# One loop over both token tiles in the expert stage of a decoder layer, with the tile addressed by a register

## The edit

The two loops of ScalarE and VectorE over pairs of heads (three and two passes on VectorE, four and two on ScalarE) become one of six. On VectorE the tile in it is a register, `i // 4`. The adds address `h` by it; the dots read `mt_rows[:, 0, :]` always, and each pass first copies the rows of its tile there (a copy of tile 0 onto itself in passes 1 to 3). Pair 4, which stood by itself, is in the loop. `finish(0)` and ScalarE's `out_squares(0)` move into the last pair, ahead of the adds of head 14, and the output rows of tile t are written to and stored from `mt_rows[:, 1 - t, :]`. The instructions of GpSimd and TensorE stay as they were.

```diff
--- before.py
+++ after.py
@@ -308,6 +308,7 @@
         routed, passed = sem("routed"), sem("passed")
         gates_ready, activated = sem("gates_ready"), sem("activated")
         rows_landed = [sem(f"rows_landed{n}") for n in range(ROWS)]
+        rows_ready = sem("rows_ready")
         dotted, weighted, diagonal = sem("dotted"), sem("weighted"), sem("diagonal")
         combined, summed, added = sem("combined"), sem("summed"), sem("added")
 
@@ -445,7 +446,7 @@
             for n in range(2 * T):
                 t, a = n // 2, n % 2 * D // 2
                 sp.wait_ge(normed, n + 1)
-                sp.dma_start(out[t * P:(t + 1) * P, a:a + D // 2], mt_rows[:, t, a:a + D // 2]).then_inc(out_landed, 16)
+                sp.dma_start(out[t * P:(t + 1) * P, a:a + D // 2], mt_rows[:, 1 - t, a:a + D // 2]).then_inc(out_landed, 16)
             sp.wait_ge(out_landed, 16 * 2 * T)
 
 
@@ -789,7 +790,7 @@
                     stage(head_no + 2)
 
             head_pair(0)
-            with act.Fori(1, heads // 4 + 1) as i:
+            with act.Fori(1, heads // 2 - 1) as i:
                 head_pair(i)
 
             def out_squares(t):
@@ -801,12 +802,10 @@
                 ins.then_inc(squares, 1)
                 root_of(N_OUT + t, 1)
 
-            out_squares(0)
-            with act.Fori(heads // 4 + 1, heads // 2 - 1) as i:
-                head_pair(i)
             gelu(heads - 2)
             diagonals(heads - 2)
             gates(heads - 1, 1)
+            out_squares(0)
             gelu(heads - 1)
             diagonals(heads - 1)
 
@@ -1156,11 +1155,14 @@
             for kind, j in AFTER_PQ:
                 step(kind, j)
 
-            def dots(head, t):
+            def token(of, t):
+                return of[:, t, :] if isinstance(t, int) else of.rearrange("p t n -> p (t n)")[:, bass.ds(t * D, D)]
+
+            def dots(head):
 
                 for k in range(TOPK):
                     dve.wait_ge(rows_landed[k], 32 * head + 16)
-                    dve.tensor_tensor_reduce(expert_rows[:, SLOTS[k], :], expert_rows[:, SLOTS[k], :], mt_rows[:, t, :], 1.0, 0.0,
+                    dve.tensor_tensor_reduce(expert_rows[:, SLOTS[k], :], expert_rows[:, SLOTS[k], :], mt_rows[:, 0, :], 1.0, 0.0,
                                              ALU.mult, ALU.add, act_in[:, k:k + 1]).then_inc(dotted, 1)
 
             def weights(head, parity):
@@ -1180,23 +1182,8 @@
                     dve.wait_ge(rows_landed[k], 32 * head + 32)
                     if not isinstance(head, int) or head or k > ON_PE:
                         dve.wait_ge(added, head * ON_PE + k - ON_PE)
-                    dve.scalar_tensor_tensor(out=h[:, t, :], in0=expert_rows[:, SLOTS[k], :], scalar=weight[:, k:k + 1],
-                                             in1=h[:, t, :], op0=ALU.mult, op1=ALU.add).then_inc(added, 1)
-
-            def pair(i, t, last=False):
-                for parity in range(2):
-                    head_no = 2 * i + parity
-                    dots(head_no, t)
-                    if last and parity:
-                        dve.sem_clear(vec_route)
-                        r.n = 0
-                        weights(head_no, parity)
-                        adds(head_no, t)
-                    else:
-                        route_half(head_no + 1, 0)
-                        weights(head_no, parity)
-                        route_rest(head_no + 1, 1 - parity)
-                        adds(head_no, t)
+                    dve.scalar_tensor_tensor(out=token(h, t), in0=expert_rows[:, SLOTS[k], :], scalar=weight[:, k:k + 1],
+                                             in1=token(h, t), op0=ALU.mult, op1=ALU.add).then_inc(added, 1)
 
             def finish(t):
 
@@ -1214,17 +1201,35 @@
                 norm_of(N_OUT + t, [(1, D)])
                 dve.wait_ge(gain_landed, 32)
                 for a in range(0, D, D // 2):
-                    dve.scalar_tensor_tensor(out=mt_rows[:, t, a:a + D // 2], in0=h[:, t, a:a + D // 2],
+                    dve.scalar_tensor_tensor(out=mt_rows[:, 1 - t, a:a + D // 2], in0=h[:, t, a:a + D // 2],
                                              scalar=rstd[:, N_OUT + t:N_OUT + t + 1], in1=final_gain[:, a:a + D // 2],
                                              op0=ALU.mult, op1=ALU.mult).then_inc(normed, 1)
 
+            def pair(i, t, last=False):
+                if not isinstance(t, int):
+                    t = dve.snap(t)
+                    dve.wait_ge(dotted, i * 2 * TOPK)
+                    dve.tensor_copy(mt_rows[:, 0, :], token(mt_rows, t)).then_inc(rows_ready, 1)
+                    dve.wait_ge(rows_ready, i)
+                for parity in range(2):
+                    head_no = 2 * i + parity
+                    dots(head_no)
+                    if last and parity:
+                        dve.sem_clear(vec_route)
+                        r.n = 0
+                        weights(head_no, parity)
+                        adds(head_no, t)
+                    else:
+                        route_half(head_no + 1, 0)
+                        weights(head_no, parity)
+                        route_rest(head_no + 1, 1 - parity)
+                        if last:
+                            finish(0)
+                        adds(head_no, t)
+
             pair(0, 0)
-            with dve.Fori(1, heads // 4) as i:
-                pair(i, 0)
-            pair(heads // 4, 1)
-            finish(0)
-            with dve.Fori(heads // 4 + 1, heads // 2 - 1) as i:
-                pair(i, 1)
+            with dve.Fori(1, heads // 2 - 1) as i:
+                pair(i, i // (heads // 4))
             pair(heads // 2 - 1, 1, True)
             finish(1)
```

## The program it belongs to

```python
def peer(xn, w_pq, sub_keys1, sub_keys2, expert_u, expert_v):
    ...
    v1, i1 = lax.top_k(s1, PEER_TOPK)
    v2, i2 = lax.top_k(s2, PEER_TOPK)
    cand = (v1[..., :, None] + v2[..., None, :]).reshape(T, PEER_HEADS, PEER_TOPK * PEER_TOPK)
    ...
    top_s, pos = lax.top_k(cand, PEER_TOPK)
    eidx = jnp.take_along_axis(cidx, pos, axis=-1)
    gate = jax.nn.softmax(top_s, axis=-1)
    ...
    def one(args):
        x_c, e_c, g_c = args
        u = expert_u[e_c]
        a = jnp.einsum('td,thkd->thk', x_c, u).astype(jnp.float32)
        w = (g_c * jax.nn.gelu(a, approximate=False)).astype(x_c.dtype)
        return jnp.einsum('thk,thkd->td', w, expert_v[e_c])
...
h = h + peer(rms_norm(h, g_ffn[l]), ...)
return rms_norm(h, g_final)
```

## Baseline

| | before |
|---|---|
| median of 3 runs | 2124.26 us (2124.07 to 2124.86) |
| profiled execution, its own time | 2125.04 us |
| span of that execution | 2123.2 us |
| PE / PEld busy | 1322.5 us (62%) / 901.2 us (42%) |
| DVE busy | 1521.6 us (72%) |
| ACT busy | 507.7 us (24%) |
| POOL busy | 907.0 us (43%) |
| gathers (queue q0) | 73728 packets, 536.90 MB, 60.9% of 16 engines' span |
| dots on DVE, 256 of 128x2048 | 583.3 us, 2291 ns of one |
| adds on DVE, 128 of 128x2048 | 301.1 us, 2352 ns of one |

### Profiler output for the unedited kernel

How to read it: one execution, slowest core, us unless ns; L and a number is a source line. 1 busy time by engine, 2 the same in 40 slices (tenths; PEclk the granted TensorE clock), 3 DMA queues, 4 the chain that set the end, 5 groups by cost and what they waited for, 6 DMA issues and landing times.

```text
span 2123.2 us, 16327 instructions
## 1 busy us (share of the span) xinstructions
PE 1322.5 (62%) x5019; PEld 901.2 (42%) x5019; DVE 1521.6 (72%) x1919; ACT 507.7 (24%) x821; POOL 907.0 (43%) x539
## 2 busy tenths in 40 slices
PE   8999999999999999235405405415405415315415
PEld 6888888888877888112202202202202102102102
DVE  5666655566545565997797797797797797797795
ACT  6545444454533453201101101101101101101101
POOL 2000000000000002677686686686685586686781
PEclk9999999999999999677757657657757667667667
DMA  8665444455553558999999999999999999999997
GB/s 273 197 181 185 150 149 149 139 174 183 176 172 110 187 170 326 422 386 421 421 422 422 421 422 422 422 422 422 421 422 422 422 422 422 422 422 422 421 421 303
DMA packets 148975, 684.23 MB, mean 322 GB/s; under 512 B 12888, under 2 KB 15280, under 8 KB 82864
## 3 DMA queue, kind: packets, MB, share of 16 engines
q0 software_dynamic: 73728, 536.90, 60.9%
q1 hardware_dynamic: 74304, 144.20, 21.4%
q10 hardware_dynamic: 880, 2.32, 0.3%
HBM read 681.28 MB, written 2.10 MB: 322 GB/s over the span
## 4 chain that ended last, share of the span: by engine, by line
PE 48%; DMA 25%; POOL 11%; issue 10%; DVE 4%; ACT 1%; POOLq 0%; SPq 0%; DVEq 0%; ACTq 0%
DMA arena<-in_expert_v_dram,expert_id 12%; DMA arena<-in_expert_u_dram,expert_id 12%; POOL arena L510 11%; PE bank L1251 11%; PE bank L1253 11%; PE bank L1252 11%; PE bank L1440 9%; DVE arena L1163 2%; PE bank L1356 1%; DVE h L1183 1%; PE bank L1363 1%; PE bank L1374 1%; PE bank L1320 1%; DMA arena<-in_w_in_dram 1%; PE bank L1324 0%
## 5 line engine op out<-in xcount | busy, mean ns | idle before, releaser
L1440 PE MATMUL bank<-arena 128*128 128x512 f32 x1024 | 479.5, 632 | 770.8 <-ACT arena L776 770.8
L510 POOL DMA_INDIRECT arena<-in_expert_u_dram,expert_id x256 | 450.9, 1761 | 1056.5 <-issue 802.9
L1440 PEld LDWEIGHTS bank<-arena 128*128 128x128 f32 x1024 | 207.1, 204 | 1042.7 <-ACT arena L776 595.5
L1163 DVE CUSTOM_DVE_ANT_0 arena<-arena 128x2048 f32<-128x2048 f32 x256 | 583.3, 2291 | 38.2 <-DMA arena<-in_expert_u_dram,expert_id 37.3
L856 DVE TENSOR_TENSOR w_lo<-arena,w_hi 128x1024 fp32r<-128x1024 f32 (+1 forms) x266 | 322.9, 1215 | 317.7 <-ACT w_hi L565 316.6
L510 POOL DMA_INDIRECT arena<-in_expert_v_dram,expert_id x256 | 440.5, 1721 | 82.4 <-issue 77.4
L1183 DVE SCALAR_TENSOR_TENSOR h<-arena,h 128x2048 f32<-128x2048 f32 x128 | 301.1, 2352 | 175.4 <-DMA arena<-in_expert_v_dram,expert_id 162.3
L565 ACT CAST w_hi<-arena 128x1024 fp32r<-128x1024 f32 (+1 forms) x266 | 275.8, 1037 | 324.6 <-PE bank L1253 306.7
L1251 PE MATMUL bank<-w_hi,xt_a_hi 128*128 128x512 f32 (+1 forms) x768 | 305.9, 398 | 1.4 <-DVE xt_a_lo L846 1.4
L1253 PE MATMUL bank<-w_hi,xt_a_lo 128*128 128x512 f32 (+1 forms) x768 | 297.8, 388 | 0.0
L1252 PE MATMUL bank<-w_lo,xt_a_hi 128*128 128x512 f32 (+1 forms) x768 | 297.2, 387 | 0.0
(11 more groups left out here) (189 smaller groups left out, 926.9 us busy)
## 6 DMA issues: line engine op xcount, KB each, us to landing
arena<-in_w_in_dram SPq DMA_DIRECT2D x56, 512.0 KB, 4.3
arena<-in_w_cv_dram SPq DMA_DIRECT2D x32, 512.0 KB, 3.7
arena<-in_w_ck_dram SPq DMA_DIRECT2D x32, 512.0 KB, 3.8
arena<-in_w_out_dram SPq DMA_DIRECT2D x32, 512.0 KB, 3.8
arena<-in_w_cq_dram SPq DMA_DIRECT2D x32, 512.0 KB, 4.1
arena<-in_w_co_dram SPq DMA_DIRECT2D x32, 512.0 KB, 3.7
arena<-in_w_pq_dram SPq DMA_DIRECT2D x32, 512.0 KB, 3.9
arena<-in_expert_u_dram,expert_id POOLq DMA_INDIRECT x256, 24.4
```

The costliest lines, as they stand in the source:

```text
L510: pool.indirect_dma_start(out=expert_rows[:, SLOTS[k], :], out_offset=None, in_=table[:, :], in_offset=bass.IndirectOffsetOnAxis(ap=expert ...
L1163: dve.tensor_tensor_reduce(expert_rows[:, SLOTS[k], :], expert_rows[:, SLOTS[k], :], mt_rows[:, t, :], 1.0, 0.0, ALU.mult, ALU.add, act_in ...
L1440: ins = pe.matmul(bank[CHUNKS * t + c][:, :], diag[:, k, :], expert_rows[:, SLOTS[k], c * NCH:(c + 1) * NCH], start=(first and k == 0), st ...
```

## Expected

The prediction took the expert rows' gathers to bound the stage in which the change acts; copies and the moved norm were to be hidden and nothing removed, so the sum was 0: 2124.3 us, range 2122.0 to 2127.0 us.

## Timing with the edit

New time over old: 0.9985, so close to no change.

The changed kernel takes 2121.55 us (median of 22 runs, 2120.94 to 2124.01) against 2124.72 us for the kernel before in the same comparison (22 runs, 2123.9 to 2127.2). The ratio is 0.9985 with a 95% interval of 0.9979 to 0.9991: faster by 0.15%, 3.2 us, a small difference but one clear of its uncertainty.

The account below looks back on a forecast made before the run.

Parts of the forecast that it names:

- the stage is bound by the gathers: From 940 to 2090 us, expert rows' gathers were said to set the pace: 421 to 423 GB/s, 16 DMA engines full.
- about ten gathers are queued: In that stretch a gather lands 24.4 us after issue, 2.49 us per 1 MB, so VectorE may run some microseconds late.
- the six row copies: Added 128x2048 copies on VectorE, at most about 2.4 us each, 14 us together, expected within its idle time.
- the norm fits between a route and the adds: First tile's norm, 7.5 us on VectorE, was to fit with a 10.3 us route into 19.5 us of idle time.
- nothing is removed from the gathers: The same 512 gathers of 1 MB in the same order, and the same tail from last row to output.
- the sum on the path is 0: Net change claimed on the path that sets the kernel's end: 0, leaving 2124.3 us as the likeliest time.
- fewer instructions could not make it faster: Faster would need fewer instructions to matter; the gather stretch showed no gap to close; faster by over 0.2% got 0.03.
- The forecast of no difference beyond 0.2%: Whole kernel: a time within 0.2% of before, given a chance of 0.90.

## Looking back

### Why the prediction was right or wrong

The main cause of the measured outcome: with one loop for both tiles VectorE's code is shorter, and three fetches of 8 KB of instructions no longer fall into the second half of the stage in which all 16 DMA engines are full with gathers. After 1200 us each such fetch puts one DMA engine, within a kernel always the same one by the look of the landings, further behind the others for good: the lag, the time from the middle one of a gather's 16 landings to the last, grows by 0.79 to 1.02 us. A gathered row counts as landed only when its slowest engine is done. The three that are gone had cost 0.84, 0.96 and 0.85 us, 2.65 us of the 3.2 us that the change brought. With VectorE's loop split in three again, the copies kept, the norm left late and the adds at fixed addresses, the kernel took 2124.71 us against 2125.05 us for the kernel before beside it; split in six, without the copies, nine fetches in place of one, it took 2129.16 us. With ScalarE's loop alone split in two again, still one fetch, it took 2121.09 us.

- That the stage is bound by the gathers: right. The rate is 421 to 423 GB/s in both kernels, and the end of the kernel follows the ninth row of the last head at 29.4 us in both.
- That about ten gathers are queued, so that VectorE may be some microseconds late: right. With the first tile's norm, 7.5 us on VectorE, moved out of the middle and nothing else changed, the time was 2124.29 us against 2124.35 us, and VectorE waited for rows where it had been catching up.
- That the six row copies, of at most 2.4 us each, are hidden: right; they took 1.22 us each, half of the bound. With VectorE's loop split in three, the kernel took 0.9998 of the time of before with them and 1.0001 without. The adds by register took 2352 ns, as before.
- That the norm fits between a route and the adds: right, with 3.71 us to spare behind it.
- That nothing is removed from the gathers, so that the sum on the path is 0, and that fewer instructions could not make it faster, as there is no gap for them to close: this is the step that failed. The bytes of the gathers are indeed the same, but the rate of a stretch and the busy share are means over 16 DMA engines, and the wait is for the slowest of them. A queue that is full has no gap to close, and for that very reason nothing absorbs an extra packet: 8 KB on one engine come out as about 0.95 us at the end. The page of the kernel before shows the queue, 28 packets on q14 named instruction; the prediction has no term for it.
- The forecast of no difference beyond 0.2% held (0.15%), and it held because the missing term is as small as 0.12% of the time, not because the sum was complete. The range began at 2122.0 us and the time was 2121.55 us; with the 2.65 us in the sum the forecast would have been about 2121.7 us.

About 0.5 us of the 3.2 us are not assigned: a part of that size, with an interval of over 1 us either way, can't be told from chance. In the two profiled executions the middle DMA engine of the changed kernel was 0.84 us ahead before any of the three fetches, and that execution of the kernel before took 2125.04 us where its median is 2124.72 us.

### What to carry to other kernels

Where all DMA engines are kept full for a long stretch, count what else goes through them in that stretch, instruction fetches too: code that is written in several loops cost about 0.95 us a fetch here, though VectorE was not seen to wait for an instruction. Look at the slowest engine of each transfer and not at the mean share: here the lag stepped up, never came back and was added to the end. A split into two loops, made because an index differs between them, can be taken back with a register address and even a copy, if the engine that pays for them has idle time, as VectorE has here (about 15 us in 80).

### What the runs showed of the hardware

- A fetch of instructions of 8 KB (queue q14, 0.33 us in the DMA's own records) delayed one DMA engine by 0.84 to 1.02 us after 1200 us, while the gathers kept it full. In one case the lag grew by 0.79 us only, as the engine had not been the last. An estimate from the gathers' rate, 8 KB at a sixteenth of 422 GB/s, gives 0.31 us; why the delay is three times that is open.
- A queue's fetches do not always delay the same DMA engine. In the kernel with VectorE's loop split in three and the copies kept, three fetches on q14 within 20 us, at 1098.67, 1113.68 and 1118.11 us, put three different ones back, from 0.84 to 1.49, from 0.34 to 1.31 and from 0.40 to 1.08 us behind the middle. A fetch of 16 KB on q8 (1.02 us in the records) at 1531 to 1534 us left the last engine about where it was and delayed another: in the kernel before, the second-last landing went from 1.36 to 1.77 us behind the middle. The next one on q8, at 2020.80 us there, did not raise the lag either (5.13 us before it, 4.93 us after).
- The Trainium skill, "Runtime: NRT & Kernel Launch", section "Instruction fetch mechanics", says that a sequencer fetches its next code page through a DMA queue of its own, and that this cost is mostly hidden. The queue is seen here, 28 packets on q14 in the kernel before. The cost is not hidden for the gathers, 0.95 us each, though VectorE's own instructions show no wait for it. The page has blocks of 16 KiB; the records here have 16,384 bytes on q8 and 8,192 on q14, and the measurement decides.
- The output store of 1 MB in the middle of the stage made the lag bulge for some rows (3.29, 3.78, 4.88, 4.42, 3.29 us in the kernel before) and left no lag behind it: the middle landing and the last both came about 2.4 us later, in either place, so the store, unlike a fetch, delayed the engines alike.
- Not of the chip, but of how the program is built: a loop whose index lies in a range that a division maps to one value yields a constant in place of a register, and code that branches on that does something else than in the longer loop. The kernels with VectorE's loop split in three and in six lost their six copies by it.
